# Own tile normed first, early index queries and key spans, head scores behind the first key feature, decay broadcasts later in SyncE's order

## What was changed

The own tile is normed first, then the other eight in order; the raw rows go through a ring of six buffers with one load each, and the loads of weights are placed between them. The list of fills begins with two `qi`, then `small` 0; these three are issued within the norm stage, behind the transposes at positions 2, 3 and 6, in banks 4 to 6, and each waits only for the tiles that it reads. The `rel` fills are put in three groups of eight behind the three spans of the first key feature, with `decay` behind them, and their results go to a place of their own in place of the convolution's input buffer. SyncE loads weights `own` 2 and 3 and feature 3 early; the broadcasts of the decay sums are issued from the slot of the second feature on, two at first, then one for each slot. ScalarE saves `U` one span earlier. The diff, cut:

```diff
+TILE_ORDER = [NT - 1] + list(range(NT - 1))
+X_RING, EARLY_FILLS = 6, 3
+
+
+def ready_at(a, b):
+
+    return max(j for j, t in enumerate(TILE_ORDER) if tile_col(t) < b and tile_col(t) + tile_rows(t) > a) + 1
+
+
...
     def on_sync(sp):
-        for t, (lo, hi) in enumerate(parts):
-            n = tile_rows(lo)
-            src = x_hist[tile_col(lo):tile_col(lo) + n * (hi - lo)].rearrange("(t p) d -> p t d", p=n)
-            sp.dma_start(xt[:n, lo:hi], src).then_inc(x_loaded[t], 16)
-            if t == 0:
-                sp.dma_start(consts[:], const_tab).then_inc(consts_in, 16)
-            if t == 1:
-                with nc.allow_non_contiguous_dma(reason="norm_w by partition"):
-                    sp.dma_start(nwT[:], norm_w.rearrange("l (k p) -> p (l k)", p=P)).then_inc(nw_loaded, 16)
-            if t == len(parts) - 2:
-                weights.load_feature(sp, 0)
+        def load(j):
+            n, c = rows_of(j), tile_col(TILE_ORDER[j])
+            if j >= X_RING:
+                sp.wait_ge(scaled, j - X_RING + 1)
+            sp.dma_start(xt[:n, j % X_RING], x_hist[c:c + n]).then_inc(x_loaded[j], 16)
+
+        load(0)
+        sp.dma_start(consts[:], const_tab).then_inc(consts_in, 16)
+        load(1)
+        with nc.allow_non_contiguous_dma(reason="norm_w by partition"):
+            sp.dma_start(nwT[:], norm_w.rearrange("l (k p) -> p (l k)", p=P)).then_inc(nw_loaded, 16)
+        load(2)
         weights.load_own(sp, 0)
+        load(3)
+        weights.load_feature(sp, 0)
+        for j in range(4, NT - 1):
+            load(j)
+        weights.load_own(sp, 1)
+        load(NT - 1)
         weights.load_feature(sp, 1)
-        weights.load_own(sp, 1)
         weights.load_feature(sp, 2)
...
+                    if TILE_ORDER[m // 2] == NT - 2:
                         nc.scalar.activation(h_own[:, 4 * (m % 2):4 * (m % 2) + 4, 0:HALO], src[:, :, P - HALO:P],
                                              ACT.Copy).then_inc(own_ready, 1)
-                    if m // 2 == NT - 1:
+                    if TILE_ORDER[m // 2] == NT - 1:
                         nc.scalar.activation(h_own[:, 4 * (m % 2):4 * (m % 2) + 4, HALO:], src,
                                              ACT.Copy).then_inc(own_ready, 1)
                     nc.scalar.activation(h_high[at], src, ACT.Copy).then_inc(high_ready, 1)
-            if t == NT - 4:
+            if t == 4:
                 act.wait_ge(weights.loaded[0], 32)
                 raw_w, high, _ = weights.split_of(0)
                 nc.scalar.activation(high, raw_w, ACT.Copy).then_inc(weights.high_ready, 1)
+            if t == 5:
+                early_fills.scalar(act, 0)
+                early_fills.scalar(act, 1)
+            if t == 8:
+                early_fills.scalar(act, 2)
 
     def on_vector(dve):
         def average(t):
-            n = tile_rows(t)
+            n = rows_of(t)
             dve.wait_ge(squared, t + 1)
             nc.vector.tensor_scalar(mean[:n, t:t + 1], ssq[:n, t:t + 1], 1.0 / D, EPS,
...
@@ -287,12 +313,14 @@
                     last = nc.tensor.transpose(tr[(2 * t + g) % 4][:, k, 0:n], xn[:n, t % 2, f:f + P],
                                                ident[:n, :n])
                 last.then_inc(turned, 1)
+            if t in (2, 3, 6):
+                early_fills.tensor(pe, {2: 0, 3: 1, 6: 2}[t])
     return Programs(on_sync, on_gpsimd, on_tensor, on_scalar, on_vector)
 
 
 class Plan:
 
-    BANKS, STAGES, Y = 8, 3, 3
+    BANKS, FIRST_BANK, STAGES, Y = 8, 4, 3, 3
     BY_DVE = ("decay", "kk")
     BY_DRAM = ("ka", "va", "za", "zb", "ga", "gb")
 
@@ -306,13 +334,15 @@
         self.own = own("qi", OFF_QI, WA) + own("qa", OFF_QA, WA) + own("qb", OFF_QB, D) + own("za", OFF_ZA, WA)
         self.own += own("zb", OFF_ZB, D) + own("ga", OFF_GA, D) + own("gb", OFF_GB, D)
         self.slots = len(self.features)
-        fills = [("small", s) for s in range(len(spans(T)))]
-        fills += [("qi", f) for f in range(4)] + [("small_turned",)]
-        fills += [("rel", h, s) for h in range(H) for s in range(len(spans(T)))] + [("decay",)]
+        fills = [("qi", 0), ("qi", 1), ("small", 0), ("small", 1), ("qi", 2), ("qi", 3), ("small", 2), ("small_turned",)]
+        rel = [("rel", h, s) for h in range(H) for s in range(len(spans(T)))]
         self.own_of = {}
         at = 2
         for n, (what, f, _) in enumerate(self.features):
-            fills += [(what, f, s) for s in range(len(spans(T)))]
+            for i in range(len(spans(T))):
+                fills += [(what, f, i)] + (rel[H * i:H * i + H] if n == 0 else [])
+            if n == 0:
+                fills += [("decay",)]
             if 2 <= n <= H + 1:
                 fills += [("kk", n - 2, g) for g in range(3)]
...
@@ -449,13 +480,13 @@
     sem = lambda n: keep.enter_context(nc.semaphore(n))
     ring = lambda name, n: [sem(f"{name}{i}") for i in range(n)]
     raw, y, smallT, qiT, arena, growT, small = (free[n] for n in ("raw", "y", "smallT", "qiT", "arena", "growT", "small"))
-    rel = raw
     kiT = y[:, Y - 1, PAD:]
     diagonal = smallT[:].rearrange("p (t i) -> p t i", t=NT)
     stage, cw, top8 = space.stage, space.cw, space.top8
 
     grow = arena[:, 0:E * NT * P].rearrange("p (s t i) -> p s t i", s=E, t=NT)
     U = arena[:, E * NT * P:].rearrange("p (s t i) -> p s t i", s=US, t=NT)
+    rel = arena[:, E * NT * P:E * NT * P + 2 * T].rearrange("p (s c) -> p s c", s=2)
     lanes = arena[0:LANES, 0:NB * BLK * BLK].rearrange("p (b i c) -> p b i c", b=NB, i=BLK)
     outer = arena[0:LANES, NB * BLK * BLK:NB * (BLK * BLK + (BLK // 2) ** 2)]
     own_E = own_decay
@@ -482,7 +513,7 @@
         eng.wait_ge(read_dve if key[0] in plan.BY_DVE else read_act, emptied[key])
 
     def bank_of(key):
-        return bank[no[key] % plan.BANKS]
+        return bank[(no[key] + plan.FIRST_BANK) % plan.BANKS]
 
...
@@ -514,22 +545,27 @@
             for k in range(CONV):
                 sp.dma_start(cw[:, k], conv_w[0, k].rearrange("(f p) -> p f", p=P)).then_inc(cw_loaded, 16)
 
+        load_feature(3)
+        load_own(2)
+        load_own(3)
         read(sp, ("small", last_span))
         sp.dma_start(kiT[DH:P], kiT[0:DH]).then_inc(ki_twice, 16)
-        o = 2
+        o = 4
         for n in range(plan.slots):
-            upto = 2 + -(-(len(plan.own) - 2) * (n + 1) // plan.slots)
-            if n + 3 <= plan.slots:
+            upto = max(o, 2 + -(-(len(plan.own) - 2) * (n + 1) // plan.slots))
+            if n and n + 3 <= plan.slots:
                 load_feature(n + 3)
             for o in range(o, upto):
                 load_own(o)
             o = upto
             if n == plan.slots - 2:
                 early_loads(sp)
-            if n == 0:
+            if n == 1:
                 sp.wait_ge(grow_saved, 16 * NT)
-                for h in range(E):
-                    load_grow(h)
+                load_grow(0)
+                load_grow(1)
+            if 2 <= n < E:
+                load_grow(n)
             if E <= n - 1 < H:
                 load_grow(n - 1)
...
+    split_seen, own_seen = -1, -1
+
+    def fill(pe, n):
+        nonlocal split_seen, own_seen
+        key = fills[n]
+        what, out = key[0], bank_of(key)
+        if n >= plan.BANKS:
+            read(pe, fills[n - plan.BANKS])
+        if what == "small":
+            tiles = ready_at(*spans(T)[key[1]])
+            pe.wait_ge(normed.high, 2 * tiles)
+            pe.wait_ge(normed.low, tiles)
+            pe.wait_ge(normed.low_by_dve, tiles)
+        if what == "qi":
+            pe.wait_ge(normed.own, 2)
+            if n + plan.FIRST_BANK >= plan.BANKS:
+                pe.wait_ge(normed.weighted, 2 * NT)
+        if what == "qb":
+            pe.wait_ge(normed.own, 4)
+        if what == "small" or (what, *key[1:2]) in plan.feature_no:
+            load = 0 if what == "small" else plan.feature_no[what, key[1]]
+            if load > split_seen:
+                split_seen = load
+                pe.wait_ge(w_low_ready, load + 1)
+            s = load % SPLIT
+            m = DH + NSM if load == 0 else P
...
@@ -765,16 +813,18 @@
             last.then_inc(grown, 1)
 
         act.wait_ge(zeroed, 3)
-        for n, key in enumerate(fills):
+        for key in fills[EARLY_FILLS:]:
             what = key[0]
             if what in plan.BY_DVE:
                 if what == "decay":
                     decay_end()
                 continue
-            take(key)
+            take(act, key)
             if what == "small_turned":
                 decay_begin()
             slot = plan.feature_no.get((what, key[1]) if len(key) == 3 else None, 0) - 1
+            if 4 <= slot < H + 4 and key[2] == last_span - 1:
+                save_u(slot - 4)
             if slot >= 0 and key[2] == last_span:
                 if conv_no(slot) is not None:
@@ -784,8 +834,6 @@
                     root_k(slot - 3)
                 if 2 <= slot < H + 2:
                     grow_exp(slot - 2)
```

(151 more changed lines are left out.)

61 lines of the change are left out of this document (5 added, 56 removed).

## What the kernel has to compute

```python
def hybrid_layer(x, ...):
    h = rms_norm(x, norm_w)                      # 16 meta rows + 1024 rows, 1024 wide
    p = h @ w_in
    (qa, ka, va, za, qi, ki, wi, qb, kb, vb, zb, bb, ab, ga, gb) = split_columns(p)
    ya = sparse_attention(qa, ka, va, qi, ki, wi, rel_bias, q_norm_w, k_norm_w)
    ya = (ya * jax.nn.silu(za)) @ w_proj_a
    qkv = causal_depthwise_conv_silu(jnp.concatenate([qb, kb, vb], axis=-1), conv_w)
    ...
    beta = jax.nn.sigmoid(bb)
    g = -jnp.exp(a_log) * jax.nn.softplus(ab + dt_bias)
    o_b = gated_delta_rule(q_b, k_b, v_b, g, beta)
    ...
    m = jax.nn.sigmoid(ga) * ya + jax.nn.sigmoid(gb) * yb
    return x + m @ w_out

# in sparse_attention: which 256 keys each query keeps
rel = jax.nn.relu(jnp.einsum('bqhd,bsd->bqhs', qi_b, k_idx))
score = jnp.einsum('bqhs,bqh->bqs', rel, wi_b) * idx_scale
_, sel = lax.top_k(score, topk)
```

## Where the time went without the edit

| | us |
|---|---|
| median of 2 runs | 683.08 (681.9 to 684.26) |
| profiled execution, its own time | 681.02 |
| its span, slowest core (core 3) | 679.4 |
| span of the other cores | 666.3 to 677.3 |
| mean granted TensorE clock, by core | 0.970 to 0.979 |
| busy in the span of core 3: TensorE, VectorE, ScalarE, GpSimd | 610.2, 449.6, 303.2, 147.0 |

### One profiled run, no edit

How to read it: one execution, slowest core, us unless ns; L and a number is a source line. 1 busy time by engine, 2 the same in 40 slices (tenths; PEclk the granted TensorE clock), 3 DMA queues, 4 the chain that set the end, 5 groups by cost and what they waited for, 6 DMA issues and landing times.

```text
span 679.4 us, 11214 instructions; the slowest of 8 cores (666.3 to 679.4 us)
## 1 busy us (share of the span) xinstructions
PE 610.2 (90%) x4469; PEld 551.5 (81%) x4469; DVE 449.6 (66%) x710; ACT 303.2 (45%) x631; POOL 147.0 (22%) x103
## 2 busy tenths in 40 slices
PE   1569895999998999999999999984889899999888
PEld 1459795999998999999999999984667788888643
DVE  1940655178685759999999999926348765656510
ACT  5722722346686565112334224331773766463500
POOL 0341034233332111222333233410003100000000
PEclk9999897999999999999999999996988989999999
DMA  7953049446655656388444533676654441394900
GB/s 213 239 58 86 23 116 240 151 142 164 195 149 189 202 168 190 97 178 241 136 135 136 159 105 135 210 234 204 140 126 101 103 101 34 75 328 149 370 10 31
DMA packets 138854, 103.03 MB, mean 152 GB/s; under 512 B 38316, under 2 KB 127260, under 8 KB 138732
## 3 DMA queue, kind: packets, MB, share of 16 engines
q1 hardware_dynamic: 121540, 82.04, 44.3%
q10 hardware_dynamic: 17264, 20.29, 8.5%
HBM read 80.04 MB, written 22.00 MB: 150 GB/s over the span
## 4 chain that ended last, share of the span: by engine, by line
PE 73%; DMA 7%; issue 7%; ACT 6%; DVE 4%; POOL 3%; SPq 1%; ACTq 0%; DVEq 0%; POOLq 0%
PE bank L97 15%; PE bank L88 11%; PE bank L89 11%; PE bank L90 11%; PE bank L1257 3%; DMA own_raw<-in_w_in 3%; PE bank L1306 2%; PE bank L1221 2%; PE bank L649 2%; PE bank L1286 2%; PE bank L1299 2%; DMA xt<-in_x_hist 2%; PE bank L1385 2%; DMA U_dram<-early_free 2%; PE bank L1363 1%
## 5 line engine op out<-in xcount | busy, mean ns | idle before, releaser
L88 PE MATMUL bank<-h_high,w_high 128*128 128x352 f32 (+3 forms) x600 | 197.7, 330 | 4.9 <-DVE h_low L232 4.9
L89 PE MATMUL bank<-h_low,w_high 128*128 128x352 f32 (+3 forms) x600 | 193.7, 323 | 0.0
L90 PE MATMUL bank<-h_high,w_low 128*128 128x352 f32 (+3 forms) x600 | 193.3, 322 | 0.0
L88 PEld LDWEIGHTS bank<-h_high,w_high 128*128 128x128 f32 (+1 forms) x600 | 112.9, 188 | 6.0 <-ACT h_high L215 5.3
L89 PEld LDWEIGHTS bank<-h_low,w_high 128*128 128x128 f32 (+1 forms) x600 | 112.7, 188 | 0.7
L90 PEld LDWEIGHTS bank<-h_high,w_low 128*128 128x128 f32 (+1 forms) x600 | 112.7, 188 | 0.3
L857 DVE SCALAR_TENSOR_TENSOR early_free<-early_free,cw 128x1040 f32<-128x1040 f32 x48 | 85.0, 1770 | 30.5 <-ACT early_free L736 29.4
L552 POOL CAST w_high<-w_raw 128x1024 fp32r<-128x1024 f32 x24 | 33.3, 1387 | 237.6 <-PE bank L90 229.7
L699 ACT ACTIVATE early_free<-bank 128x352 f32<-128x352 f32 (+3 forms) x77 | 31.3, 451 | 94.6 <-PE bank L90 86.1
L97 PE MATMUL bank<-own_raw,h_own 128*128 128x256 f32 x256 | 60.2, 390 | 6.9 <-DMA own_raw<-in_w_in 6.9
L554 POOL TENSOR_TENSOR w_low<-w_raw,w_high 128x1024 fp32r<-128x1024 f32 x24 | 63.5, 2646 | 2.0
(11 more groups left out here) (221 smaller groups left out, 963.5 us busy)
## 6 DMA issues: line engine op xcount, KB each, us to landing
own_raw<-in_w_in SPq DMA_DIRECT2D x22, 1024.0 KB, 7.1
w_raw<-in_w_in SPq DMA_DIRECT2D x24, 512.0 KB, 7.4
y_dram<-early_free ACTq DMA_DIRECT2D x16, 576.0 KB, 3.2
branch_space<-y_dram SPq DMA_DIRECT2D x18, 512.0 KB, 5.4
early_free<-grow_dram SPq DMA_DIRECT2D x8, 576.0 KB, 7.4
U_dram<-early_free ACTq DMA_DIRECT2D x8, 576.0 KB, 5.5
branch_space<-U_dram SPq DMA_DIRECT2D x8, 512.0 KB, 7.5
branch_space<-in_w_proj_b SPq DMA_DIRECT2D x2, 2048.0 KB, 12.3
```

Source lines behind the costliest of these rows:

```text
L88: nc.tensor.matmul(out, w_high, x_high, start=(k == 0), stop=False)
L89: nc.tensor.matmul(out, w_high, x_low, start=False, stop=False)
L90: last = nc.tensor.matmul(out, w_low, x_high, start=False, stop=(k == len(ws) - 1))
```

## A guess before measuring

TensorE was taken to bound the kernel, the change acting on its first 120 us. Terms 7 + 4.0 - 1.3 + 9.2 = 18.9 us, less 3 us lost later, gave 667.5 us, range 659 to 679 us.

## On the chip

The kernel now needs 2.4% less time.

The changed kernel takes 666.31 us (median of 12 runs) against 685.13 us; the ratio is 0.976, interval 0.971 to 0.980. In some executions one die runs at a lower clock and the time is longer; the medians hold these executions, and the ratios compare only those without them. The profiled execution took 662.42 us, its slowest core (core 7) 660.6 us; the other cores took 649.7 to 660.1 us. The spread of the cores is 11 us, against 13 us before.

A forecast was written before the change was run, and what follows sets the result against it.

The forecast's parts named there:

- own weights no longer wait behind the broadcasts: TensorE's own_raw block: the load no longer stands behind the grow broadcasts, giving 6.86 us idle and about 2.3 us slow block.
- The early fills and first spans: Norm stage: 9.2 us of fills moved in, about 6 us given back, plus 4 us from span 1: 7 us net.
- The first `small` span within the norm: Norm stage, VectorE setting the pace: 7 us of small(0) delays the last tiles' transposes; about 6 us given back overall.
- The `rel` fills (index scores) behind the first key feature: Behind k0's products: fills paced by VectorE's head sums cost TensorE only 9.6 us for 24; the remaining 4.0 us is hidden.
- The turned `small` rows: After the last `small` span: small_turned now waits for ScalarE's read of that span, 1.3 us lost.
- a lead between 300 and 400 us: VectorE, busy 97.82 of 100 us there beside a full TensorE, can keep a lead but makes up no delay.
- 3 us lost later: Later in the kernel: decay work sits behind k0 and first convolutions start later than TensorE's gain allows; 3 us taken off.
- The way to the other side: Early weights starve the norm, late broadcasts hold GpSimd's weight splits; TensorE stalls some 25 us, end about 690 us; slower 0.05.

## Review

### Why the prediction was right in its time and wrong in its parts

The forecast was 667.5 us, 659 to 679 us; the kernel took 666.31 us, against 685.13 us for the kernel before (ratio 0.976, 0.971 to 0.980). The total agrees, but one large part was missing from the sum and others were too big.

The main cause of the gain is that TensorE comes to its key-by-key products (`kk`, 144 matmuls in eight groups, one behind each of eight features) 12.7 us sooner and that nothing takes this head start away again. In the traces (means of the eight cores) the first of these products starts at 113.4 us in place of 126.1 us, the stretch to the last one takes 117.2 us in place of 120.0 us, and the last feature ends at 432.4 us in place of 448.0 us. Three things did it:

- SyncE's new order takes away TensorE's wait for own weights behind the broadcasts of the decay sums (1.8 to 6.9 us by core) and the slow matmuls behind it: 6.1 us at the first product.
- The new list of fills and the norm give 6.6 us more there: the first product starts at 120.0 us without them and at 113.4 us with them.
- The store of U one span earlier takes away VectorE's waits for it (19.8 us on the slowest core before, none after), for which TensorE waited in turn. That is 2.8 us of the stretch, and it keeps what the other two win.

The last point is why the parts do not add up. Moved alone on the kernel before, SyncE's order gained nothing (ratio 1.002, 0.998 to 1.006), as the stretch grew to 127.0 us; the store of U one span earlier, alone, gave 0.986 (0.976 to 0.997), and both together 0.986 (0.980 to 0.991). That pair is 0.0144 of the whole gain of 0.0242, so about 9.9 of the 16.6 us that the ratio makes, and the rest of 6.7 us agrees with the 6.6 us that the traces give to the fills and the norm.

Point by point:

- The prediction said that own weights no longer wait behind the broadcasts, worth 9.2 us. The wait went as said, and the 16 matmuls behind it fell from 5.95 to 3.62 us. As a term that adds up it is wrong. Alone it was worth nothing: the slowest core was 10.5 us sooner at the first key-by-key product, but the stretch of these products grew from 120.0 to 127.0 us, as the third store of U landed after 13.1 to 15.5 us in place of 9.2 to 11.2 us, VectorE stood for it up to 11.9 us, and TensorE behind VectorE. Taken out of the whole change it costs 0.018 of the time of before, about 12 us, since then TensorE waits 12.9 to 16.9 us on every core.
- The store of U one span earlier had no term in the prediction. This is the step that failed most. Undone in the whole change it costs about 9 us by the times (0.989 against 0.976) and 5.3 us at the last feature, and the stretch grows by 5.1 us. The wait was in the trace before, 19.8 us of VectorE between 100 and 300 us; TensorE lost only 2.4 us directly behind it on that core, so it looked harmless. But where its stores landed later, TensorE stood behind it too.
- The early fills and first spans were put at 7 us net. That is too much for the fills: with them issued behind the norm the kernel took 0.974 (0.968 to 0.979), which is no loss that can be measured; in the traces they are worth 2.1 us at the last feature.
- The first `small` span within the norm was said to delay the last tiles and give 6 us back. The norm did end later, but for another reason. The last transposes start at 38.3 us before, at 42.7 us after, and at 42.1 us with the fills taken out of the norm, so the fills account for 0.6 us at most. The rest goes with longer waits of ScalarE for x tiles (8.7 to 11.8 us by core in place of 5.6 to 7.4 us); that their new loads are the cause is argued, not isolated.
- The `rel` fills (index scores) behind the first key feature were to hide 4.0 us. About right: with them ahead of that feature the last feature ends 4.7 us later; they took 11.44 us in place of 9.06 us and waited 6.91 us in place of 1.02 us for the copy of the index keys. The 4.0 us had counted the pace alone and not the wait for the copy. The time did not resolve it (0.977, 0.971 to 0.984).
- The turned `small` rows were to lose 1.3 us to ScalarE's read. They lost 0.99 us, with 1.02 us more of waiting for that copy.
- VectorE was to keep a lead between 300 and 400 us, with 3 us lost later. The lead was kept: from the last key-by-key product to the last feature the kernel before and the changed one both take 201.8 us, and from there to the end 223.5 and 223.8 us. No 3 us were lost there.
- The way to the other side occurred in part. The x tiles came later, as said above. The late broadcasts did hold GpSimd, for 14.4 to 17.0 us by core, but that held nobody else: TensorE waited for nothing between 100 and 300 us in the changed kernel.

That the sum came out was luck: the fills were put too high and 3 us were taken off that were not lost, a term for SyncE's order was counted that is worth nothing without the store of U, and the store was left out.

### What to carry to other kernels

Before a wait is priced, ask what limits the stretch behind it. A wait of an engine that costs its neighbour little today can grow when something else is moved: here VectorE's longest wait for a store grew from at most 7.8 us to as much as 11.9 us by core, and of the slowest core's 10.5 us of head start 2.9 us were left. List such waits next to the ones on the critical engine, above all waits for a buffer that is freed by a DMA issued late in a slot. And where several parts of a change act in one path, test them alone and undone: the same order of loads was worth nothing alone and about 12 us inside the whole.

### What the runs showed of the hardware beyond this

Of eight stores of U (576 KB each) from one core, with SyncE's order changed alone, the landing took 3.4 to 13.8 us, median 6.0 us, so with two buffers it is the slowest landings that make the writer wait, and the median does not show them:
```profile
DMA to landing us min/median/max: 3.4/6.0/13.8
```
In the changed kernel, with each store issued one span earlier, the median by core is 3.6 to 4.2 us, against 5.2 to 6.9 us before. So the earlier issue brought a quicker landing as well; what the later one meets was not isolated. This is core 7 of the changed kernel:
```profile
DMA to landing us min/median/max: 3.6/4.2/11.4
```
